# Loading x and the first two weight slabs in whole transfers, with TensorE at work on a cleared buffer meanwhile

### What is the reference?

```python
def swiglu(x, w_gate, w_up, w_down):
    return (jax.nn.silu(x @ w_gate) * (x @ w_up)) @ w_down
...
    for i in range(DEPTH):
        ff1 = swiglu(x, ffn_w_gate[i, 0], ffn_w_up[i, 0], ffn_w_down[i, 0])
        x = layer_norm(ALPHA * x + 0.5 * ff1, ln_g[i, 0], ln_b[i, 0])
        ...  # token mixing: attention and spatial gating (i = 0), short convolution (i = 1)
        x = layer_norm(ALPHA * x + mix, ln_g[i, 1], ln_b[i, 1])
        ff2 = swiglu(x, ffn_w_gate[i, 1], ffn_w_up[i, 1], ffn_w_down[i, 1])
        x = layer_norm(ALPHA * x + 0.5 * ff2, ln_g[i, 2], ln_b[i, 2])
        x = x + (p[i] @ ple_w_proj[i]) * jax.nn.sigmoid(x @ ple_w_gate[i])
    return x
```

### Which lines change?

x comes in one transfer, and so do slab 0 and slab 1; ScalarE and VectorE still split them in the same pieces, but after the whole has landed. Ahead of the first products TensorE multiplies the cleared buffer `kz` (float32, 128 x 194 columns) 26 times into a bank that nothing reads; the clearing of `kz` moves to the front of GpSimd's list and has its own semaphore.

```diff
@@ plan_slots
-        load.append(slot.count(s) + (1 if s else 0))
+        load.append(slot.count(s) + 1)
...
@@ block.sync
-            load_x(0)
-            load_head(0)
-            load_head(1)
-            load_x(1)
-            load_head(2)
-            load_head(3)
-
-            for half, signal in enumerate((second_loaded, loaded[1])):
-                c = slice(half * SLAB // 2, (half + 1) * SLAB // 2)
-                sp.dma_start(raw[1][:, c], weights[1][:, c]).then_inc(signal, 16)
+            sp.dma_start(x[:, :, :], xT).then_inc(x_loaded, 16)
+            for n in range(2):
+                sp.dma_start(raw[SLOT[n]][:, :], weights[n]).then_inc(loaded[SLOT[n]], 16)
...
@@ block.gpsimd
+            nc.gpsimd.memset(kz[:, :, :], 0.0).then_inc(kz_cleared, 1)
             nc.gpsimd.memset(eps[:, 0:1], LN_EPS).then_inc(setup_ready, 1)
             nc.gpsimd.memset(eps[:, 1:2], LN_EPS / ALPHA ** 2).then_inc(setup_ready, 1)
-            nc.gpsimd.memset(kz[:, :, :], 0.0).then_inc(setup_ready, 1)
...
@@ block.scalar
+            act.wait_ge(x_loaded, 16)
             for h in range(QUADS):
-                act.wait_ge(x_loaded[h], 16)
                 k = slice(h * PER, (h + 1) * PER)
                 nc.scalar.activation(x_hi[:, k, :], x[:, k, :], ACT.Copy).then_inc(first_hi, 1)
+            act.wait_ge(loaded[0], 16)
+            for h in range(QUADS):
                 for i in (2 * h, 2 * h + 1):
-                    act.wait_ge(head_loaded[i], 16)
                     c = slice(i * PIECE, (i + 1) * PIECE)
                     nc.scalar.activation(w_hi[:, 0, c], raw[0][:, c],
                                          ACT.Copy).then_inc(head_hi if i < HEAD - 1 else hi_ready, 1)
-            for half, (arrived, signal) in enumerate(((second_loaded, second_hi), (loaded[1], hi_ready))):
-                act.wait_ge(arrived, 16)
+            act.wait_ge(loaded[1], 16)
+            for half, signal in enumerate((second_hi, hi_ready)):
                 c = slice(half * SLAB // 2, (half + 1) * SLAB // 2)
                 nc.scalar.activation(w_hi[:, 1, c], raw[1][:, c], ACT.Copy).then_inc(signal, 1)
...
@@ block.tensor, first_ffn
+                pe.wait_ge(kz_cleared, 1)
+                for _ in range(WARM_START):
+                    nc.tensor.matmul(bank[IDLE_BANK][:, 0:WIN], kz[:, 0, 0:P], kz[:, 1, :], start=True, stop=True)
                 for f in range(FT):
```

More of the change, by code:

```diff
@@ L225, in build_program @@
         hi_ready, lo_ready, slab_used = sem("hi_ready"), sem("lo_ready"), sem("slab_used")
-        x_loaded = [sem(f"x_loaded{h}") for h in range(QUADS)]
-        head_loaded = [sem(f"head_loaded{i}") for i in range(HEAD)]
+        x_loaded = sem("x_loaded")
         head_hi, head_lo = sem("head_hi"), sem("head_lo")
-        second_loaded, second_hi, second_lo = sem("second_loaded"), sem("second_hi"), sem("second_lo")
+        second_hi, second_lo = sem("second_hi"), sem("second_lo")
         const_loaded, mixer_loaded, out_stored = sem("const_loaded"), sem("mixer_loaded"), sem("out_stored")
+        kz_cleared = sem("kz_cleared")
         setup_ready, angle_ready, table_ready = sem("setup_ready"), sem("angle_ready"), sem("table_ready")
@@ L311, in down_banks @@
             return FIRST_DOWN_BANKS if (layer, half) == (0, 0) else DOWN_BANKS
-        IDLE_BANK, AFTER_TURN = 6, 14
+        IDLE_BANK, AFTER_TURN, WARM_START = 6, 14, 26
         BEFORE_TURN = {(0, 1): 22, (0, 2): 0, (1, 0): 22, (1, 1): 38, (1, 2): 20}
@@ L459, in setup @@
                 act.wait_ge(const_loaded, 16 * N_CONST)
-                act.wait_ge(setup_ready, 6)
+                act.wait_ge(setup_ready, 5)
                 nc.scalar.activation(ident_r[:, :], ident, ACT.Copy).then_inc(ident_ready, 1)
@@ L591, in attention_mixer @@
                 act.wait_ge(k_turned, 1)
+                act.wait_ge(kz_cleared, 1)
                 for head in range(KV):
```

### What does the profiler show before the change?

The page is one execution under the profiler, slowest core; times in us unless marked ns, Lnnn a source line. Parts: engine busy times, 40 slices in busy tenths (PEclk is TensorE's granted clock), DMA queues, the critical chain, the costliest instruction groups (busy, mean ns, idle before and its releaser), DMA issues.

```text
span 622.3 us, 7921 instructions; the slowest of 8 cores (618.9 to 622.3 us)
## 1 busy us (share of the span) xinstructions
PE 595.0 (96%) x3120; PEld 421.1 (68%) x3120; DVE 493.2 (79%) x523; ACT 414.7 (67%) x468; POOL 8.8 (1%) x14
## 2 busy tenths in 40 slices
PE   2999999999999989999999899999999999999997
PEld 2999999977767757556656555656575575566564
DVE  3578877754367878888888898989789999888995
ACT  4666666543348767777875877777767577777963
POOL 1002000000000010000000000000000000000000
PEclk9999999999999999999999999999999999999999
DMA  8999999845549964999999999999999999999910
GB/s 205 321 299 311 331 330 335 298 140 203 186 153 302 331 227 153 323 322 334 341 343 345 321 319 332 344 343 340 321 339 344 340 339 344 323 338 339 333 66 18
DMA packets 27973, 180.09 MB, mean 289 GB/s; under 512 B 4893, under 2 KB 5215, under 8 KB 6561
## 3 DMA queue, kind: packets, MB, share of 16 engines
q1 hardware_dynamic: 27937, 179.59, 86.3%
HBM read 179.31 MB, written 0.26 MB: 289 GB/s over the span
## 4 chain that ended last, share of the span: by engine, by line
PE 81%; DVE 10%; ACT 3%; DMA 3%; SPq 1%; issue 1%; DVEq 0%; ACTq 0%
PE bank L1092 20%; PE bank L1094 20%; PE bank L1093 20%; PE bank L1232 10%; DVE w_lo L710 7%; PE bank L1234 4%; PE bank L1264 3%; DMA raw<-weights 3%; PE bank L1178 2%; ACT w_hi L435 2%; PE bank L1127 1%; SPq L363 1%; PE bank L1303 0%; ACT L440 0%; SPq L375 0%
## 5 line engine op out<-in xcount | busy, mean ns | idle before, releaser
L710 DVE TENSOR_TENSOR w_lo<-raw,w_hi 128x2048 fp32r<-128x2048 f32 x167 | 377.2, 2287 | 61.1 <-ACT w_hi L435 60.9
L435 ACT ACTIVATE w_hi<-raw 128x2048 fp32r<-128x2048 f32 x167 | 313.1, 1910 | 43.8 <-PE bank L1094 39.4
L1092 PE MATMUL bank<-w_hi,x_parts 128*66 128x512 f32 (+3 forms) x392 | 153.6, 392 | 1.0 <-DVE w_lo L710 0.8
L1094 PE MATMUL bank<-w_hi,x_parts 128*66 128x512 f32 (+3 forms) x392 | 152.6, 389 | 0.0
L1093 PE MATMUL bank<-w_lo,x_parts 128*66 128x512 f32 (+3 forms) x392 | 152.6, 389 | 0.0
L1232 PE MATMUL bank<-x_parts,w_hi 128*128 128x388 f32 x352 | 107.4, 374 | 12.6 <-DVE w_lo L715 11.4
L1234 PE MATMUL bank<-x_parts,w_lo 128*128 128x194 f32 x352 | 91.0, 258 | 0.0
L1092 PEld LDWEIGHTS bank<-w_hi,x_parts 128*66 128x66 f32 (+1 forms) x392 | 54.6, 139 | 34.7 <-DVE w_lo L710 2.5
L1094 PEld LDWEIGHTS bank<-w_hi,x_parts 128*66 128x66 f32 (+1 forms) x392 | 54.2, 138 | 35.1
L1232 PEld LDWEIGHTS bank<-x_parts,w_hi 128*128 128x128 f32 x352 | 68.5, 195 | 13.5 <-issue 10.2
L1093 PEld LDWEIGHTS bank<-w_lo,x_parts 128*66 128x66 f32 (+1 forms) x392 | 54.4, 139 | 30.9
(11 more groups left out here) (165 smaller groups left out, 484.6 us busy)
## 6 DMA issues: line engine op xcount, KB each, us to landing
raw<-weights SPq DMA_DIRECT2D x167, 1024.0 KB, 16.0
raw<-weights SPq DMA_DIRECT2D x4, 256.0 KB, 8.9
raw<-weights SPq DMA_DIRECT2D x2, 512.0 KB, 9.2
x<-xT SPq DMA_DIRECT2D x2, 388.0 KB, 6.6
sgu_gain<-sgu_gb SPq DMA_DIRECT2D x1, 512.0 KB
spatial_E<-sgu_wT SPq DMA_DIRECT2D x1, 264.0 KB
outT<-x SPq DMA_DIRECT2D x2, 128.0 KB, 2.0
spatial_M<-sgu_wT SPq DMA_DIRECT2D x1, 136.1 KB
```

The costliest lines, as they stand in the source:

```text
L435: nc.scalar.activation(w_hi[:, n % RING, :], raw[SLOT[n]][:, :], ACT.Copy).then_inc(hi_ready, 1)
L710: nc.vector.tensor_tensor(w_lo[SLOT[n]][:, :], raw[SLOT[n]][:, :], w_hi[:, s, :].bitcast(F32), ALU.subtract).then_inc(lo_ready, 1)
L1092: nc.tensor.matmul(out, a_hi, w_hi[:, n % RING, c], start=start, stop=False)
L1094: return nc.tensor.matmul(out, a_lo, w_hi[:, n % RING, c], start=False, stop=stop)
```

### What were the times without the change?

| what | before |
|---|---|
| time, median of 3 runs | 625.47 us (623.34 to 626.0) |
| profiled execution: time, span of the slowest core | 624.11 us, 622.3 us |
| spans of the 8 cores | 618.9 to 622.3 us |
| busy: TensorE, VectorE, ScalarE | 96%, 79%, 67% of the span |
| transfers, mean | 289 GB/s |
| transfers, slices 0 to 7 of 40 (15.6 us each), GB/s | 205 321 299 311 331 330 335 298 |
| transfers, slices 8 to 15, GB/s | 140 203 186 153 302 331 227 153 |
| chain that ended last, TensorE's share | 81% |

### Faster or slower?

The edit hardly moved the run time (-0.28%).

The changed kernel took 622.58 us (median of 18 runs), the kernel before in the same rounds 624.57 us (18 runs). The ratio is 0.9972, with a 95% interval of 0.9962 to 0.9982: 0.28% faster, about 1.75 us (0.0028 x 624.57). One of the 18 runs after (690.47 us, granted clock 0.81 to 0.82 on the four cores of one die) and two of before (689.05 and 692.0 us) are left out of that ratio, and so are two later runs of that kind (658.63 us of the kernel before, 692.45 us with slab 3 behind slab 4).

A forecast was written before the change was run, and what follows sets the result against it. The prediction took TensorE as the bound of the first FFN, held at first by arriving x and slab 0 and its low clock. The first block ending 3.6 us earlier should reach the end: 622.0 us, range 620.0 to 625.4 us.

The forecast's parts named there:

- the likelier case: Whole kernel: faster by over 0.5%, chance 0.52, against 0.41 for within 0.5% and 0.07 for slower by over 0.5%.
- So the second and third block don't wait: First FFN, TensorE: with slab 2 split 4 to 5 us earlier than 20.24 us, the second and third block don't wait.
- The gain should reach the end: After the first block: 3.6 us carries through, as TensorE bounds the first FFN and later transfers wait for slots it frees.
- The first block's end: First block on TensorE: 16 pairs of 0.29 us end near 17.0 us instead of 20.65, 3.6 us earlier.
- the 8 to 9 us that were forecast: Opening transfers: with full rows slab 0 lands at 8 to 9 us, its split parts complete at 11.5 to 12.5 us.
- I expect it 4 to 5 us earlier: Split of slab 2, before from 20.24 us: expected 4 to 5 us earlier.
- The cleared products behaved as forecast: Opening, TensorE: 26 products from about 1.3 us, 8 slow and 18 quick, end at about 12.3 us, when slab 0 is ready.
- The way to a slower kernel: Opening: cleared products take 17 us, hold the first block until 18.3 us; it ends 2 us later, total about 627.7 us.

### Why was the prediction right in direction and too high in size?

What set the gain: with x, slab 0 and slab 1 in whole transfers, the next slabs land earlier, slab 3 by 1.15 us, and TensorE's waits for them end earlier. Slabs count from 0; a block is the 16 pairs of products on one slab, so the fourth block uses slab 3. It starts at the later of two limits: the end of TensorE's own third block, and 6.86 us after ScalarE begins to split slab 3. The rest of the kernel follows it. In the traces slab 3's split began 1.15 us earlier (22.45 to 21.30 us, mean of 8 cores), the fourth block 1.16 us (29.33 to 28.17), the mean span 1.04 us (620.25 to 619.21).

Four runs bear this out. Whole transfers without the cleared products gave the same ratio as the full change, 0.9972: the second block started as late as before (19.03 us), but the waits behind it were gone, and the fourth came at 28.38 us. The cleared products without the whole transfers gave 1.0006. With Silu's table loaded early, which shortens the chain behind slab 3, the ratio was 0.9952. Putting slab 3's transfer behind slab 4's turned the gain into a loss, 1.0049.

One execution is a small sample of when slab 3 lands: its split began at 22.45 and 21.91 us with pieces (without and with cleared products) and at 21.30, 20.17 and 20.23 us with whole transfers (also without cleared products, and with an early table load). The measured gain, 1.75 us, is also larger than the shift of the mean, since the metric takes the slowest core: in the rounds that had whole transfers without the cleared products (11 runs, beside 22 of the kernel before) the mean span fell from 619.90 to 618.93 us, that of the slowest core from 621.93 to 620.33 us. Why the cores came closer together was not tested.

Point by point:

- Forecast: 622.0 us, 3.5 us less than 625.47, faster by over 0.5% as the likelier case. Measured: 622.58 us, 0.28% or 1.75 us faster. The direction was right and the time was within the range; the gain was half of what was forecast, and the likelier case was not what happened. That the time came so near the forecast is partly luck: the kernel before took 624.57 us in these rounds instead of 625.47, and the gain did not come from where it was expected.
- "So the second and third block don't wait", and then at once "The gain should reach the end": this is the step that failed. The forecast followed the first three blocks and stopped one short. Before the change the fourth already waited 1.12 us on the core that was read (core 3), for the low part of slab 3: that row stood in the trace. TensorE's gain in the first block, from a quicker pace, could be worth no more than slab 3 allowed: with the cleared products alone the second block came 1.44 us earlier and the time did not move.
- The first block's end, forecast 3.6 us earlier (17.0 against 20.65 us): the second block started at 18.45 us on the slowest core (2.2 us earlier), and 17.52 against 19.05 us as the mean of 8 cores (1.5 us earlier). On core 3 itself, the core that the forecast was read from, it started at 16.89 us, almost as forecast. But the forecast took one core, the slowest, for all: before the change the second block started between 18.12 and 20.65 us, depending on the core, and after it another core was the slowest. And slab 0 came later than the 8 to 9 us that were forecast: its split began at 9.7 to 11.8 us, and on most cores slab 1 was then waited for.
- "I expect it 4 to 5 us earlier", of slab 2: its split began 1.6 us earlier (18.92 to 17.30 us, means). The whole transfers did move more in the first 10 us (212 against 152 GB/s, some 0.6 MB or 1.8 us at 330 GB/s), but the next 10 us moved less (317 against 333 GB/s, 0.16 MB or 0.5 us). The difference, 1.3 us, agrees with slab 3's 1.15.
- The cleared products behaved as forecast: they ended at 12.50 us on the slowest core (forecast 12.3), and the first block ran at the quick pace. Their worth was the error: with them TensorE was done with the third block at about 27.2 us (22.48 us and 4.68 us for a block, means), and then waited for slab 3 until 28.17 us. Without them it started the fourth block at 28.38 us, only 0.2 us later.
- "The gain should reach the end", from the fourth block on: right. Span minus the start of the fifth block was 586.1 to 586.6 us in six kernels, whether the head was shortened or lengthened.
- The way to a slower kernel, cleared products at half clock that hold the first block until 18.3 us, did not happen: they ended by 12.9 us on every core.

The chain behind slab 3 was shown by shortening it: with Silu's table loaded at the start instead of between slab 3's split and the first Silu, the fourth block came 1.1 us earlier (28.17 to 27.06 us) and waited on no core; the ratio was 0.9952 beside 0.9972. The Trainium skill, "ScalarE: Activation LUTs", section "What ACT_TABLE_LOAD costs", gives about 1283 ns for the load itself; the trace agrees (1.28 us). Its section "Table sets: the hidden batching unit" says that cheap functions such as copy are in every set; the trace agrees, as with Silu's table loaded at 0.73 us the copies and Silu of the first feed-forward stage run without another load (the next one is at about 120 us).

Not settled: whether the rows' length or the number of transfers made the first 10 us quicker; the two were changed together. What the cleared products are worth once the table is loaded early is not settled either.

### What carries over to other kernels?

At the start of a kernel follow each of the first blocks to what releases it, not only the one that the change touches, and take the later of two limits at each: TensorE's own work, and the last piece of data with all that stands ahead of it in the in-order lists of the engines that prepare it. A gain on the limit that is not the later one is a longer wait. Read the start on every core: before the change the cores differed by 3.6 us in the start of slab 3's split (20.87 to 24.43 us), more than the whole change was worth.

### What did the runs show of the hardware?

- A long wait in the steady work can cost more than its length. With slab 3's transfer put behind slab 4's, TensorE waited 3.2 to 4.1 us on the eight cores; all of them then ran at the slow pace for a while, 0.54 us for a pair of products (388 and 194 columns) instead of 0.29, on core 6 with a granted clock of 0.50 (1.2 GHz), and the fourth block took 2.2 us longer (6.92 us instead of 4.73). In the run with the cleared products alone two cores fell to that pace, after waits of 1.82 and 2.04 us; in the changed kernel the waits of 1.15 to 1.50 us were not followed by it.
- In the opening the profile's granted clock doesn't show the pace. Before the change it is given as 1.00 for the first 20 us of core 3, while pairs took 0.54 us from 14.2 to 20.2 us, as slow as those under 0.50 later. The Trainium skill, "TensorE: Matmul & The Clock Gate", section "What's actually happening", says that the default state is the throttled one and that activity releases it; the pace of the pairs agrees with that, the recorded clock of the opening doesn't.
- Sixteen engines at work don't mean full rate: in the first 10 us the 16 DMA engines of core 3 were busy for a share of 0.75 with pieces and 0.80 with whole transfers, but moved 122 and 228 GB/s.
